# Attention units spread over a tile's slots, weight stores split over two tiles, a third slot for x

## The edit

The units of a tile are attached to slots at equal distances up to near the tile's end, and the four pool steps become one after each q chunk of group 2. TensorE does transposes three and P·V four slots after the scores; VectorE normalizes one step after the row maximum, and ScalarE computes exponentials last in a step. P gets a third buffer. Of the weight blocks, the odd ones from 7 on are not stored in tile 0 but cast again and stored in tile 1. x has a third slot from use 8 on, and the first three residual loads are issued earlier; the square for a block's second norm is moved. The constants' load is split.

```diff
 def _slots(nb):
     s = [("q", 1, c) for c in range(4)]
     s += [("u", j, i) for j in range(2) for i in range(nb)]
-    s += [("pool", 0, 0), ("pool", 1, 0)]
...
+    for c in range(4):
+        s += [("q", 2, c), ("pool", c, 0)]
+    s += [("ga", 0, c) for c in range(4)] + [("gp", 0, c) for c in range(4)]
...
-    begin = (0, s2, s3, s3 + 9)
+    third, fourth, end = (s.index(x) - 5 for x in (("gp", 0, 3), ("gp", 1, 3), ("ga", 3, 0)))
+    begin = (0, third // 2, third, fourth, end + 1)
     unit = {}
     for g in range(4):
-        for i in range(nb):
-            for e in range(2):
-                unit[begin[g] + 2 * i + e] = (g, i, e)
+        for a in range(2 * nb):
+            unit[begin[g] + a * (begin[g + 1] - begin[g]) // (2 * nb)] = (g, a // 2, a % 2)
...
-    P = at("P", 63.5, [128, 2, 4, 256], BF16)
+    P = [at(f"P{i}", (63.5, 65.5, 128)[i], [128, 4, 256], BF16) for i in range(3)]
...
-    xr = at("xr", 112, [128, 2, 2048], F32)
+    xr = [at(f"xr{i}", (112, 120, 104)[i], [128, 2048], F32) for i in range(3)]
...
+    def is_cast(m):
+        return m < NBLK or m >= NW1 or (m < 2 * NBLK and m % 2 == 1 and m - NBLK >= 7)
+    def is_stored(m):
+        return (m < NBLK and (m < 6 or m % 2 == 0)) or (NBLK <= m < 2 * NBLK and is_cast(m))
...
# TensorE, at slot n
-                if n - 3 in unit:
-                    pv(k, *unit[n - 3])
-                if n - 2 in unit:
+                if n - 4 in unit:
+                    pv(k, *unit[n - 4])
+                if n - 3 in unit:
                     p_transposes()
                 if n in unit:
                     scores(k, *unit[n])
...
# ScalarE, in the prologue of tile k
+            if k:
+                square_x1(k - 1, 0)
...
-                if k and n in (0, 2, 5, 7):
-                    i = (0, 2, 5, 7).index(n)
+                if k and n in (0, 3, 5):
+                    i = 1 + (0, 3, 5).index(n)
...
# ScalarE, at step n
+                if n - 4 in unit:
+                    p_evac()
+                if n:
+                    gemm_evac(k, *slots[n - 1])
+                if n - 5 in unit and unit[n - 5][2] == 1:
+                    av_evac(k, *unit[n - 5][0:2])
                 if n - 1 in unit:
-                    exps()
+                    exps(k)
...
# VectorE, at step n
                     row_max(k, *unit[n - 1])
-                if n and slots[n - 1][0] in ("ga", "gp"):
-                    gate(k, *slots[n - 1])
-                if n - 1 in unit:
+                if n - 2 in unit:
                     normalize()
+                kind, g, c = slots[n - 1] if n else ("", 0, 0)
+                if kind in ("ga", "gp"):
+                    gate(k, kind, g, c)
...
# GpSimd, behind the preparation of the next tile's x
+            for i in range(3):
+                load_x("res", k - 1, i)
```

More of the change, by code:

```diff
@@ L96, in _slots @@
         s += [("ga", g, c) for c in range(4)] + [("gp", g, c) for c in range(4)]
-    begin = (0, s2, s3, s3 + 9)
+    third, fourth, end = (s.index(x) - 5 for x in (("gp", 0, 3), ("gp", 1, 3), ("ga", 3, 0)))
+    begin = (0, third // 2, third, fourth, end + 1)
     unit = {}
     for g in range(4):
-        for i in range(nb):
-            for e in range(2):
-                unit[begin[g] + 2 * i + e] = (g, i, e)
+        for a in range(2 * nb):
+            unit[begin[g] + a * (begin[g + 1] - begin[g]) // (2 * nb)] = (g, a // 2, a % 2)
+    assert len(unit) == 8 * nb
     return s, unit
@@ L210, in build_program @@
     ck_in, hist_in, uh_in, gb_in = S("ck_in"), S("hist_in"), S("uh_in"), S("gb_in")
-    x_in = [S(f"x_in{i}") for i in range(2)]
+    x_in = [S(f"x_in{i}") for i in range(3)]
     x_done, sq_done, rx_rdy = S("x_done"), S("sq_done"), S("rx_rdy")
@@ L224, in build_program @@
     s_full, t_full, v_full = S("s_full"), S("t_full"), S("v_full")
-    s_read, nm_rdy, skb_rdy, p_exp, p_rdy = [S(n) for n in ("s_read", "nm_rdy", "skb_rdy", "p_exp", "p_rdy")]
+    s_read, skb_rdy, p_exp, p_rdy = [S(n) for n in ("s_read", "skb_rdy", "p_exp", "p_rdy")]
     pt_rdy, av_rdy, ta_rdy, g_used, mix_rdy, f_rdy = [S(n) for n in ("pt_rdy", "av_rdy", "ta_rdy", "g_used", "mix_rdy",
@@ L277, in build_program @@
             elif kind == "pool":
-                for uc in range(4 * g, 4 * g + 4):
-                    place(("pl", k, uc))
+                place(("pl", k, 2 * g))
+                place(("pl", k, 2 * g + 1))
             else:
@@ L344, in dn_no, with stored_from, x_slot, x_before @@
         return (0 if p == 0 else 8 * 36) + e * 4 * nt + a
+    def is_cast(m):
+        return m < NBLK or m >= NW1 or (m < 2 * NBLK and m % 2 == 1 and m - NBLK >= 7)
+    def is_stored(m):
+        return (m < NBLK and (m < 6 or m % 2 == 0)) or (NBLK <= m < 2 * NBLK and is_cast(m))
+    def stored_from(s, m):
+        return sum(1 for a in range(s, min(m + 1, 2 * NBLK), 4) if is_stored(a))
     def w_landed(m):
         s = m % 4
[L349 to L355, removed]
+        same = [a for a in range(s, m + 1, 4) if is_cast(a) == is_cast(m)]
+        return (w_cast if is_cast(m) else w_load)[s], 16 * len(same)
+    def x_slot(n):
+        return n % 2 if n < 8 else (n - 8) % 3
+    def x_before(n):
+        for a in range(n - 1, -1, -1):
+            if x_slot(a) == x_slot(n):
+                return a
+        return None
     def x_landed(n):
@@ L359, in x_landed @@
             return x_first[n % 2], 16 * (n // 2 + 1)
-        return x_in[n % 2], 16 * (n // 2 - 1)
+        return x_in[x_slot(n)], 16 * sum(1 for a in range(4, n + 1) if x_slot(a) == x_slot(n))
     def staged(k, i):
@@ L393, in sync_program @@
         for m in range(NBLK):
-            s = m % 4
-            sp.wait_ge(*w_landed(m))
-            sp.dma_start(out=wscr[m], in_=wsl[:, s, :, :]).then_inc(w_kept[s], 16)
+            if is_stored(m):
+                sp.wait_ge(*w_landed(m))
+                sp.dma_start(out=wscr[m], in_=wsl[:, m % 4, :, :]).then_inc(w_kept[m % 4], 16)
         for m in range(NBLK, NW1):
             s, j = m % 4, m % NBLK
+            if is_cast(m):
+                continue
             sp.wait_ge(w_free, m - 3)
-            if m < NBLK + 4:
-                sp.wait_ge(w_kept[s], 16 * ((NBLK - 1 - s) // 4 + 1))
+            if m < 3 * NBLK:
+                if is_stored(m - 4):
+                    sp.wait_ge(w_kept[s], 16 * stored_from(s, m - 4))
+                first = j if is_stored(j) else NBLK + j
+                sp.wait_ge(w_kept[first % 4], 16 * stored_from(first % 4, first))
             sp.dma_start(out=wsl[:, s, :, :], in_=wscr[j].rearrange("p (k n) -> p k n", k=8)).then_inc(w_load[s], 16)
+            if is_stored(m - 1) and m - 1 >= NBLK:
+                sp.wait_ge(*w_landed(m - 1))
+                sp.dma_start(out=wscr[j - 1 if j else NBLK - 1], in_=wsl[:, (m - 1) % 4, :, :]).then_inc(w_kept[(m - 1) % 4], 16)
             if m in (NW1 - 7, NW1 - 5, NW1 - 3):
@@ L468, in cast_w @@
                 gp.wait_ge(w_free, m - 3)
-                if m < NBLK:
-                    gp.wait_ge(w_kept[s], 16 * (m // 4))
-            src = source1(m) if m < NBLK else blocks2[m - NW1]
+                if is_stored(m - 4):
+                    gp.wait_ge(w_kept[s], 16 * stored_from(s, m - 4))
+            src = source1(m % NBLK) if m < NW1 else blocks2[m - NW1]
             gp.dma_start(out=wsl[:, s, :, :], in_=src).then_inc(w_cast[s], 16)
@@ L475, in load_x @@
             n = x_use[kind, k, i]
-            gp.wait_ge(x_done, n - 1)
-            gp.dma_start(out=xr[:, n % 2, :], in_=x_rows(m0(k) + i)).then_inc(x_in[n % 2], 16)
+            if x_before(n) is not None:
+                gp.wait_ge(x_done, x_before(n) + 1)
+            else:
+                gp.wait_ge(v_full, UNITS[0])
+            gp.dma_start(out=xr[x_slot(n)][:], in_=x_rows(m0(k) + i)).then_inc(x_in[x_slot(n)], 16)
         def rms_of(n):
@@ L519, in post @@
                 n = x_use["res", k, i]
-                rms_of(n)
                 gp.wait_ge(x_done, n + 1)
+                if i + 3 < nb:
+                    load_x("res", k, i + 3)
                 gp.dma_start(out=x1s[gb0 + i], in_=f[:, i, :]).then_inc(x1_out[i], 16)
                 if i + 2 < nb:
-                    load_x("res", k, i + 2)
                     rms_of_f(k, i + 2)
+                rms_of(n)
                 gp.wait_ge(h2_rdy, gb0 + i + 1)
@@ L530, in post @@
                     cast_w(NW1 + 3)
-        gp.dma_start(out=cstb[:], in_=cst_d).then_inc(c_pool, 16)
+        gp.dma_start(out=cstb[:, C_ID:C_END], in_=cst_d[:, C_ID:C_END]).then_inc(c_pool, 16)
         gp.memset(epsc, EPS)
@@ L540, in pool_program @@
             rms_of(x_use["prep", 0, i])
-        gp.dma_start(out=ckb[:], in_=ck.rearrange("b k c -> k b c")).then_inc(ck_in, 16)
         for m in range(2, 4):
             cast_w(m)
+        gp.dma_start(out=ckb[:], in_=ck.rearrange("b k c -> k b c")).then_inc(ck_in, 16)
+        gp.dma_start(out=cstb[:, 0:C_ID], in_=cst_d[:, 0:C_ID]).then_inc(c_pool, 16)
```

(105 more changed lines are left out.)

17 lines of the change are left out of this document (7 added, 10 removed).

## The program it belongs to

```python
h = rmsnorm(x, norm_attn_pre)
q, k, v, u, ga, gp = split_proj(h, w_in)              # 2048 -> 7680
a, k_state, v_state = attn_fn(q, k, v)                # window 128, 4 KV heads, 32 query heads
p, u_state = pool_branch(u_hist, u, pos0, w_pool, pool_scale)
mixed = jax.nn.sigmoid(ga) * a + jax.nn.sigmoid(gp) * p
x = x + rmsnorm(jnp.einsum('btd,de->bte', mixed, w_out), norm_attn_post)
h2 = rmsnorm(x, norm_mlp_pre)
f = jnp.einsum('btf,fd->btd', jnp.square(jax.nn.relu(jnp.einsum('btd,df->btf', h2, w_up))), w_down)
x = x + rmsnorm(f, norm_mlp_post)
# sink_softmax, for one head:
m = jnp.maximum(jnp.max(s, axis=-1), sk)
p = jnp.exp(s - m[..., None])
denom = jnp.sum(p, axis=-1) + jnp.exp(sk - m)
return p / denom[..., None]
```

## The kernel as it stood

| what | before |
|---|---|
| time, median of 3 runs (range) | 3945.95 us (3941.83 to 3955.24) |
| the profiled execution, time | 3939.48 us |
| its span, slowest core (core 6) | 3938.4 us |
| mean granted TensorE clock of the cores | 0.947 to 0.958 |
| busy: TensorE / VectorE / ScalarE / GpSimd | 88% / 40% / 25% / 7% |
| TensorE busy from 100 to 200, 1100 to 1200, 2200 to 2300 us | 79.68, 79.80, 100.00 us |
| granted clock in the same three stretches | 0.86, 0.88, 1.00 |
| DMA share in the same three stretches | 0.95, 0.23, 0.51 |
| DMA issues, us to landing: wsl from w_in / from wscr | 19.5 / 6.8 |
| DMA store of a weight block, us to landing | 8.3 |

### One profiled run, no edit

How to read it: one execution, slowest core, us unless ns; L and a number is a source line. 1 busy time by engine, 2 the same in 40 slices (tenths; PEclk the granted TensorE clock), 3 DMA queues, 4 the chain that set the end, 5 groups by cost and what they waited for, 6 DMA issues and landing times.

```text
span 3938.4 us, 52171 instructions; the slowest of 8 cores (3902.3 to 3938.4 us)
## 1 busy us (share of the span) xinstructions
PE 3468.9 (88%) x18728; PEld 1724.6 (44%) x18728; DVE 1570.0 (40%) x2944; ACT 975.4 (25%) x2516; POOL 264.9 (7%) x377
## 2 busy tenths in 40 slices
PE   4788688887889778887889999999989899999996
PEld 2333333344345334444445555555544344444442
DVE  1356245553454445445423222332245422333336
ACT  2345234442443344434110110001102100000002
POOL 1000110002001000100010000000000000000000
PEclk9899899998889899989989999999999899999998
DMA  9988972346225424622575444454457744545564
GB/s 196 191 172 166 210 245 84 113 163 230 107 87 207 183 107 161 227 91 105 159 134 81 69 65 65 65 75 69 62 114 152 161 69 71 86 65 86 80 123 140
DMA packets 229944, 495.95 MB, mean 126 GB/s; under 512 B 9182, under 2 KB 184798, under 8 KB 198508
## 3 DMA queue, kind: packets, MB, share of 16 engines
q0 software_dynamic: 187440, 236.94, 36.4%
q1 hardware_dynamic: 42252, 255.66, 17.8%
HBM read 585.79 MB, written 89.91 MB: 172 GB/s over the span
## 4 chain that ended last, share of the span: by engine, by line
PE 61%; DVE 15%; DMA 10%; ACT 8%; issue 5%; POOL 1%; DVEq 0%; ACTq 0%; SPq 0%; POOLq 0%
PE bank L611 36%; PE bank L889 23%; ACT P L1011 6%; DVE small L1190 4%; DVE sS L1186 4%; DVE P L1209 2%; DMA wsl<-w_in 2%; DMA xr<-xp 2%; DMA wsl<-w_up 2%; DMA wsl<-w_out 2%; DMA wsl<-wscr 1%; PE bank L770 1%; ACT small L1009 1%; DVE small L1194 1%; DVE small L1196 1%
## 5 line engine op out<-in xcount | busy, mean ns | idle before, releaser
L611 PE MATMUL bank<-wsl,upT 128*128 128x512 bf16 x4352 | 946.5, 380 | 8.7 <-DMA wsl<-w_down 4.5
L611 PE MATMUL bank<-hT,wsl 128*128 128x384 bf16 (+1 forms) x4000 | 840.5, 369 | 69.9 <-DMA wsl<-w_in 31.4
L611 PEld LDWEIGHTS bank<-wsl,upT 128*128 128x128 bf16 x4352 | 426.5, 98 | 525.4 <-issue 16.1
L611 PEld LDWEIGHTS bank<-hT,wsl 128*128 128x128 bf16 x4000 | 399.6, 103 | 467.9 <-issue 184.5
L1113 ACT ACTIVATE ta<-bank 128x384 f32<-128x384 f32 (+1 forms) x320 | 157.0, 531 | 1531.1 <-PE bank L889 1485.3
L889 PE MATMUL bank<-h2Ta,wsl 128*128 128x384 bf16 x3072 | 504.4, 328 | 21.9 <-DMA wsl<-w_up 19.6
L1363 DVE TENSOR_TENSOR acc<-bank,acc 128x512 f32<-128x512 f32 x476 | 327.1, 691 | 455.9 <-PE bank L611 455.9
L1333 DVE TENSOR_TENSOR upT<-ta 128x384 bf16<-128x384 f32 (+1 forms) x320 | 185.0, 608 | 731.9 <-ACT ta L1113 731.6
L889 PE MATMUL bank<-h2Tb,wsl 128*128 128x512 bf16 x2048 | 445.5, 380 | 18.8 <-DMA wsl<-w_up 18.8
L889 PEld LDWEIGHTS bank<-h2Ta,wsl 128*128 128x128 bf16 x3072 | 301.7, 98 | 224.1 <-issue 26.7
L889 PEld LDWEIGHTS bank<-h2Tb,wsl 128*128 128x128 bf16 x2048 | 200.9, 98 | 262.2 <-issue 22.0
(11 more groups left out here) (120 smaller groups left out, 2100.3 us busy)
## 6 DMA issues: line engine op xcount, KB each, us to landing
wsl<-wscr SPq DMA_DIRECT2D x152, 1024.0 KB, 6.8
wsl<-w_up POOLq DMA_DIRECT2D x64, 1024.0 KB, 9.7
wsl<-w_down POOLq DMA_DIRECT2D x64, 1024.0 KB, 12.1
wscr<-wsl SPq DMA_DIRECT2D x38, 1024.0 KB, 8.3
wsl<-w_in POOLq DMA_DIRECT2D x30, 1024.0 KB, 19.5
xr<-xp POOLq DMA_DIRECT2D x29, 1024.0 KB, 10.3
x1s<-f POOLq DMA_DIRECT2D x17, 1024.0 KB, 11.7
yp<-acc SPq DMA_DIRECT2D x32, 512.0 KB, 6.9
```

Of the source, the lines that this page charges most:

```text
L611: m = pe.matmul(out, lhsT=lhs_of(kc), rhs=rhs_of(kc), start=(kc == 0), stop=(kc == kcn - 1))
```

## Timing with the edit

New time over old: 0.961, so faster.

The changed kernel takes 3793.08 us and 3794.97 us. Against the kernel before (3941.83 to 3955.24 us, median 3945.95 us) the ratio is 0.961, with a 95% interval of 0.959 to 0.963: about 152 us less. Three more runs of it, and one of the kernel before, fell in a slower state of the chip (in one, a die's cores had a clock of 0.82 against 0.95 and the kernel took 4253 us), and such runs are left out of every comparison here.

A forecast was written before the change was run, and what follows sets the result against it. It took the first half's dense attention to be bound by a VectorE-ScalarE loop of 6.9 us per unit. Its terms, -140 - 25 - 30 - 12 - 15 + 20, were rounded to -190 us of 3946: 3755 us, range 3680 to 3850 us.

The forecast's parts named there:

- a loop of 6.9 us per unit: First half, attention units in consecutive slots: VectorE and ScalarE set 6.9 us per unit; normalizing a slot later opens this.
- the even spread of the units: First half, attention: slots without a unit stand between units, giving each some 7 us of TensorE work beside it.
- some 7 us of TensorE work beside each unit: First half, attention: with units spread over the slots, each has some 7 us of TensorE work beside it.
- 130 to 150 us less waiting for the copy of P: Before the P·V matmuls: of TensorE's 166.4 us waiting for ScalarE's copy of transposed P, 130 to 150 us go.
- 25 us less in small waits for scores and P: First half, attention: about 25 us of TensorE's small waits for scores and P go with the opened loop.
- 30 us less at the tiles' turns, by the third slot for x: Tiles' turns: x loaded earlier frees most of 25.9 us for qT and a like tanh wait, together about 30 us.
- 12 us less in tile 0, 20 us more in tile 1, by the split stores and second casts: Tile 0 writes 16 blocks less and its weights start sooner, 10 to 15 us; tile 1's recasts cost 15 to 20 us.
- 15 us from the granted clock: Dense stretches: the granted clock, 0.89 against 1.00 where TensorE never pauses, regains some, 15 us, as gaps stay.
- The strongest way to the other side: First half: VectorE, with gates beside every unit, sets a longer period while tile 1 awaits casts: 4010 us; slower 0.04.

## Looking back

### Why the prediction was right, and where it was wrong

**The main cause.** The prediction said that in a dense stretch attention was bound by a loop of 6.9 us per unit through VectorE and ScalarE, since VectorE waited for a unit's exponentials before it took the next unit's row maximum, and that normalizing a slot later opens this loop. That is the main cause of the 152 us. With only VectorE's order put back in the changed kernel the time rose from 3794 to 3874 and 3885 us; with the units packed in consecutive slots as well it rose to 3994 us, and the units came 6.95 us apart from mask add to mask add. With the units packed and the loop open they came 4.4 to 5.1 us apart (medians of the tiles), and the kernel took 3779 to 3794 us. And with the attention part alone (placement, orders, distances and third buffer of P), everything else as before, it took 3786 to 3797 us, which is all of the gain.

**Two causes were named, and one gives nothing here.** The prediction named the even spread of the units beside the opened loop and did not separate the two. With the units packed again the kernel is as fast (ratio 0.9586, interval 0.9549 to 0.9623, against 0.961): the spread is worth nothing while the loop is open. It is worth about 115 us only when the loop is closed (3994 us against 3879 us, the mean of 3874 and 3885): units two slots apart then follow each other in 7.9 to 8.4 us, with two slots of matmuls in that time, where adjacent ones take 6.9 to 7.4 us with one. The forecast of some 7 us of TensorE work beside each unit held only for those two slots apart, 73 of 131 pairs.

**The sum.** It forecast 190 us less and the measured gain is about 152 us; the time, 3793 us, lies in the range of 3680 to 3850 us, 38 us above the point of 3755 us. The terms add up to 202 us less, not 190, so by them the miss is 50 us. That it is no larger is in part luck: the attention and turn terms were too large, the clock term too small. By terms:

- *130 to 150 us less waiting for the copy of P.* It fell by 118.0 us, from 166.4 to 48.4 us, and 19.3 us of new waiting for the copy of P·V out of its bank stands against that. With the sample units' part (8.4 to 4.5 us) the net is 102.6 us less. The term was too large.
- *25 us less in small waits for scores and P.* They were 27.0 us and are 2.6 us, 24.4 us less: right.
- *30 us less at the tiles' turns, by the third slot for x.* This step failed. The waits for the copy of q fell from 33.3 us (25.9 and 7.4) to 2.2 us, but waits for the copies of k (13.1 us) and v (1.3 us) came in their place, since ScalarE squares the residual's rows (1.91 us each) right before it copies k, and the gates' tanh went from 15.5 to 32.5 us: 48.8 us before, 49.1 us after. Of the tanh's 32.5 us, 14.0 us stand at the end of tile 1 and are a price of the second casts, not of the third slot. With the third slot and all stores in tile 0 these waits are 31.2 to 40.5 us over the eight cores (median 34.9 us), against 28.8 to 50.6 us (42.4 us) before and 39.2 to 52.2 us (46.9 us) with the attention part alone and two slots. So the slot is worth some 8 to 12 us of waits, not 30, and the time does not show it: 3797 and 3807 us with it, 3786 to 3797 us without. The prediction took one wait on the chain for the whole cost of the turn.
- *12 us less in tile 0, 20 us more in tile 1, by the split stores and second casts.* The first was half the measured size. With all stores back in tile 0 that tile was 24.2 us longer and tile 1 23.8 us shorter (24.4 and 24.7 us by the medians of the cores), so the split moves 24 us and gains nothing. In tile 0 the DMA share was 0.80 from 100 to 450 us with the split and 0.90 without it. With the attention part alone tile 0 did not get shorter at all (median 441.9 us against 439.1 us before), and on the slowest core its waits for w_in grew from 33.1 to 68.4 us: what attention gave back there, the arrival of weights took.
- *15 us from the granted clock.* This term was too small. In the dense stretches compared the clock went from 0.89 to 0.97, the 128x384 matmuls over hT from 349 to 337 ns, and TensorE's busy time fell by 55.1 us on the slowest cores and by 40.0 us by the medians of eight, with the same instructions. An estimate from the mean clocks, span times what the clock lacks to 1, gives 194 us before and 161 us after (medians), 34 us less. The Trainium skill, in "TensorE: Matmul & The Clock Gate", section "Part 1: The HAM clock gate", says that "the default state is throttled, and activity releases the throttle"; the trace agrees, with 1.00 (2.4 GHz all the time) from 2200 to 2300 us, where TensorE is busy for 100.00 us, and a mean of 0.85 in the changed kernel from 100 to 200 us, where it is busy for 72.69 us.

**Where the missing gain went.** The waits of TensorE account for the fall in idle time. Up to 2100 us they are 102.6 and 24.4 us less for attention, 6.5 us less around the pooling, 0.3 us more at the turns, 5.6 us less for the first x and 4.0 us less for w_up, but 20.9 us more for w_in, 10.5 us more for the stored weights, 2.3 us less for w_out and 18.4 us for the constants. All rows together are 94.9 us less to 2100 us and 89.3 us less over the whole kernel, where 89.6 us was measured. Waits for weights and constants thus took back 47.5 us of what attention gave, and those for the first x and w_up gave 9.6 us; the prediction had put all transfers at 8 us more, net. The strongest way to the other side, VectorE paced by the gates beside each unit, did not come: without gates its own work on a unit takes 4.4 us, and in a dense stretch of the changed kernel it is busy 68.20 us of 100.

Not settled: whether VectorE's order alone, in the kernel before, would give the gain, and which of TensorE's longer distances, ScalarE's order and the third buffer of P the opened loop needs. They were kept in every run; only VectorE's half was undone. Nor is the closed loop the whole difference to the kernel before: with it closed and the units spread, the kernel was still 69 us faster (3879 us against 3948 us).

### What to carry to other kernels

Look in the chain of waits for a period that repeats and names no matmul: if two helper engines alternate in it, one may be waiting in its own order for work that the other could finish meanwhile. Moving that wait one step behind the next independent operation took the period from 6.95 to 4.4 us here, and no spreading of the work was needed. Before crediting a change that shifts traffic or adds a buffer, ask what is late next: the split stores moved 24 us from one tile to the other, 14 us of it as a wait for x rows that were issued behind the second casts; and of 33.3 us of waits for the copy of q that the third slot for x was to end, only 2.2 us were left, but 14.4 us for copies of k and v came in their place.

### What the runs showed of the hardware

Short waits cost TensorE twice. By the medians of the eight cores of one execution each, 104.6 us of waiting left the kernel and 40.0 us of busy time with it, while the cores' mean granted clocks rose (0.947 to 0.958 before, 0.956 to 0.961 after), with the same 18728 matmuls. That is 0.4 us of busy time for each microsecond of wait. With VectorE's loop closed again 55.7 us of waiting and 20.5 us of busy time came back, and with the units packed as well 133.5 and 58.8 us, again about 0.4. The two slowest cores alone would give 0.6 (55.1 / 89.6).

A weight block of 1 MB cast from f32 on GpSimd's queue took a median of 16.4 us to land over the changed kernel, and one loaded as bf16 on SyncE's queue 6.9 us; the same tile with 16 more casts and stores was 24 us longer (412.3 against 388.5 us), 14.0 us of it the wait for x behind the casts, though the DMA share from 430 to 850 us rose only from 0.57 to 0.77.
